# The first mixer of a two-block transformer kernel, planned by a clock of its chains' steps

### What does this kernel compute?

```python
def first_block(x, c, ...):              # x is 256 x 2048
    sh1, sc1, g1, sh2, sc2, g2 = split(silu(c) @ w_ada + b_ada)
    h = rms_norm(x) * (1 + sc1) + sh1
    proj = h @ w_in                      # 2048 x (1536 ret + 1984 rwkv + 3072 moba)
    ret_out  = retention(proj[ret])      # 4 heads, chunks of 128
    rwkv_out = rwkv7(proj[rwkv])         # 8 heads; low-rank codes -> decay, a, gate; recurrent in time
    moba_out = block_attention(proj[moba])  # 8 heads of 128
    x = x + g1 * (concat(ret_out, rwkv_out, moba_out) @ w_out)
    h = rms_norm(x) * (1 + sc2) + sh2    # needs sh2, sc2: the modulation "ffn"
    x = x + g2 * conv_glu_ffn(h)
# second_block: attention and pooling, branches, "@ w_o", then a 2048 -> 8192 -> 2048 MLP
```

### What was edited?

The mixers' chains no longer take a step every so many halves. Each step has two lengths in the plan, how long it holds TensorE and how long after it the next step of its chain is due; the plan keeps a time `now`, adds 1.45 us per half and each step's own length, and takes whichever step is due first. The order of groups becomes ret (3), moba's first half (3), codes, rwkv (3), moba's second half (3), `w_out` (4). The ret chains run before the rwkv units, in the buffers that both share. The loads of ret, rwkv, codes and moba are issued by SyncE and no longer by ScalarE. `w_out` runs two column groups at once: both take the six parts of ret and moba first, and both wait for rwkv's two parts afterwards. `w_o` of the second block runs two groups at once too, four parts of each and then the other four. `mods` keeps its period of three halves; while the plan waits for a chain it counts each jump of its clock as one half.

```diff
+    HALF = 1.45
     def __init__(self):
-        self.items, self.streams, self.passed, self.ticks = [], [], set(), 0
+        self.items, self.streams, self.passed, self.ticks, self.now = [], [], set(), 0, 0.0
...
+    def timed(self, name, steps, start):
+        s = {"name": name, "labels": [x[0] for x in steps], "steps": steps, "at": 0, "period": 0, "due": self.now + start}
+        self.streams.append(s)
...
+            if s["period"] == 0:
+                _, length, after = s["steps"][s["at"]]
+                self.now += length
+                s["due"] = self.now + after
...
+        self.now += self.HALF
         for s in list(self.streams):
-            if self.ticks % s["period"] == s["phase"]:
+            if s["period"] and self.ticks % s["period"] == s["phase"]:
                 self.step(s)
+        while True:
+            due = [s for s in self.streams if s["period"] == 0 and s["due"] <= self.now and self.can(s)]
+            if not due:
+                return
+            self.step(min(due, key=lambda s: s["due"]))
     def need(self, passed):
         while passed not in self.passed:
             assert self.streams, passed
-            for s in list(self.streams):
+            free = [s for s in self.streams if s["period"] == 0 and self.can(s)]
+            if free:
+                s = min(free, key=lambda s: s["due"])
+                if s["due"] > self.now:
+                    self.now = s["due"]
+                    self.ticks += 1
+                    for x in [x for x in self.streams if x["period"]]:
+                        if self.ticks % x["period"] == x["phase"]:
+                            self.step(x)
                 self.step(s)
+            else:
+                for s in list(self.streams):
+                    self.step(s)
+    def can(self, s):
+        label = s["labels"][s["at"]]
+        return not label.startswith("?") or label[1:] in self.passed
...
+    weights(ins["w_in_ret"], range(3), k_full)
+    weights(ins["w_in_moba"], [0, 2, 4], k_full)
     weights(ins["w_in_codes"], [0], k_full, RW_CODES)
     weights(ins["w_in_rkv"], range(3), k_full)
-    weights(ins["w_in_moba"], [0, 2, 4, 1, 3, 5], k_full)
-    weights(ins["w_in_ret"], range(3), k_full)
-    weights(ins["w_out"], range(4), [1, 2, 3, 0])
+    weights(ins["w_in_moba"], [1, 3, 5], k_full)
+    for g in (0, 2):
+        weights(ins["w_out"], [g, g + 1], [0, 2, 3])
+        weights(ins["w_out"], [g, g + 1], [1])
...
-    weights(ins["w_o_2"], range(4), k_full)
+    for g in (0, 2):
+        for k in ((0, 1), (2, 3)):
+            weights(ins["w_o_2"], [g, g + 1], k)
...
+    def open_product(act, width, freed_by, order):
+        x = {"act": act, "pair": turn[0] % 2, "order": list(order), "at": 0}
         turn[0] += 1
-        order = list(order or range(k_tiles // PART_KT))
-        for n, part in enumerate(order):
-            if before_last is not None and n == len(order) - HALVES:
-                before_last()
-            i = made["used"]
+        x["free"] = pair_freed[x["pair"]]
+        pair_freed[x["pair"]] = list(freed_by)
+        return x
+    def go_on(x, n_parts):
+        act, pair, order = x["act"], x["pair"], x["order"]
+        for n in range(x["at"], x["at"] + n_parts):
+            part, i = order[n], made["used"]
             while made["parts"] <= i:
                 make_part()
-            waits = list(ready[act, part]) + (pair_freed[pair] if n == 0 else [])
+            waits = list(ready[act, part]) + (x["free"] if n == 0 else [])
             halves[i] = (act, part, pair, n == 0, n == len(order) - 1, waits)
             for t in range(TT):
                 plan.do("half", i, t)
@@ -561,8 +606,13 @@
                     if pending:
                         plan.do(*pending.popleft())
                 plan.advance()
-        pair_freed[pair] = list(freed_by)
+        x["at"] += n_parts
...
-    CODES = ["zero"] + [f"{n}{t}" if n else "" for t in range(TT) for n in ("load", "", "shift", "act", "", "turn")]
+    CODES = [("zero", 0, 4)]
+    for t in range(TT):
+        CODES += [(f"load{t}", 0, 6), (f"shift{t}", 0, 2.5), (f"act{t}", 0, 2), (f"turn{t}", 0.9, 1)]
...
-        RWKV += [f"load{t}", "", f"shift{t}", f"lora{t}", "", f"decay{t}", "", f"turn{t}"]
-        RWKV += [f"pair{n}.{t}" for n in range(len(KINDS))] + [f"solve{t}"]
-        RWKV += [f"level{x}{y}.{t}" for x in range(1, 6) for y in "ab"]
-        RWKV += [f"chunk{c}{y}.{t}" for c in range(2) for y in "abc"] + [f"norm{t}", f"bonus{t}", f"out{t}"]
+        RWKV += [(f"load{t}", 0, 7), (f"shift{t}", 0, 2), (f"lora{t}", 1.0, 6), (f"decay{t}", 1.2, 8), (f"turn{t}", 2.2, 3)]
+        RWKV += [(f"pair0.{t}", 1.6, 1.5), (f"pair1.{t}", 1.6, 1.5), (f"pair2.{t}", 0.7, 2), (f"solve{t}", 0, 4)]
+        for x in range(1, 6):
+            RWKV += [(f"level{x}a.{t}", 0.9, 1.3), (f"level{x}b.{t}", 1.8 if x < 5 else 0.9, 2.2)]
+        for c in range(2):
+            RWKV += [(f"chunk{c}a.{t}", 2.0, 1.0), (f"chunk{c}b.{t}", 1.1, 1.0), (f"chunk{c}c.{t}", 4.0, 2.0 if c == 0 else 0)]
+        RWKV += [(f"norm{t}", 0, 6), (f"bonus{t}", 0, 6), (f"out{t}", 0.5, 0.5)]
...
+                l.wait_ge("fence.h", "codes.done1", "codes.turn1", f"ret{q}.stored", f"ret{q}.out", f"ret{q}.gated")
+                l.dma(u.par[:, :, :], ins["rwkv_par"].to_broadcast([P, 5 * RW_WIDTH]).rearrange("p (j n) -> p j n", j=5)[:, :, cc]).then_inc(*l(None, 16))
+            l.wait_ge("parked_rkv", [f"{n}.gated{t - 1}", f"{n}.out{t - 1}"] if t else None)
+            l.dma(u.cur[:, :, :], third(proj_rw[t * P + 1:(t + 1) * P + 1, 0:3 * RW_WIDTH])).then_inc(*l(None, 16))
...
-    RET = ["load", "", "turn", "score0", "value0", "score1", "value1", "", "out"]
+    RET = [("load", 0, 7), ("turn", 0.9, 1.5), ("score0", 0.8, 1.8), ("value0", 0.7, 0), ("score1", 0.8, 1.8), ("value1", 0.7, 8), ("out", 0.9, 1)]
...
-        l.wait_ge(f"rw{pair}.y_sum1.1", f"rw{pair}.y1.1", f"rw{pair}.state2.1", "parked_ret")
...
+        l.wait_ge("fence.h", "parked_ret")
...
-    MOBA = ["load0"]
+        st.wait_ge(f"ret{pair}.o_t")
+        st.dma(mixed_t[:, 2 * pair:2 * pair + 2, :], x["o_t"]).then_inc(*st(f"ret{pair}.stored", 16))
+    MOBA = [("load0", 0, 6)]
     for h in range(MB_HEADS):
-        MOBA += ["", f"turn{h}", f"score{h}"] + ([f"?moba_parked{(h + 1) // 4}", f"load{h + 1}"] if h + 1 < MB_HEADS else [""]) + [f"norm{h}", f"p_turn{h}", f"value{h}"]
+        MOBA += [(f"turn{h}", 0.5, 1.5), (f"score{h}", 0.9, 2)]
+        load = [(f"load{h + 1}", 0, 3)] if h + 1 < MB_HEADS else []
+        MOBA += load if h != 3 else []
+        MOBA += [(f"norm{h}", 0, 1.5), (f"p_turn{h}", 0.5, 1.5), (f"value{h}", 0.7, 0)]
+        MOBA += [("?moba_parked1", 0, 0), *load] if h == 3 else []
...
-    mixed_order = [2, 3, 4, 5, 6, 7, 0, 1]
+    mixed_order = [0, 1, 4, 5, 6, 7, 2, 3]
+    mixed_slot = lambda pair: mix_in[:, mixed_order.index(pair) % 4, :, :]
...
-    def residual(key, act, which, order=None, before_last=None):
-        for n in range(D // NW):
-            pair, done = product(act, KT, NW, [f"res_{key}.gated{n}"], order, before_last if n == 0 else None)
-            plan.do("residual", key, which, n, pair, done)
+    def residual(key, act, which, order, n_early, before_late):
+        for n in range(0, D // NW, 2):
+            both = [open_product(act, NW, [f"res_{key}.gated{m}"], order) for m in (n, n + 1)]
+            for x in both:
+                go_on(x, n_early)
+            if n == 0:
+                before_late()
+            for m, x in zip((n, n + 1), both):
+                pair, done = go_on(x, len(order) - n_early)
+                plan.do("residual", key, which, m, pair, done)
...
+    mb_q = MB_WIDTH // NW
+    def park_moba(half):
+        for j in range(3):
+            park("a", proj_mb, (j * mb_q + half) * NW, f"parked_moba{half}", "mix")
+        plan.passed.add(f"moba_parked{half}")
+    for j in range(3):
+        park("a", proj_ret, j * NW, "parked_ret", "mix")
+    for pair in range(RET_HEADS // 2):
+        plan.timed(f"ret{pair}", RET, 5)
+    park_moba(0)
+    plan.timed("moba", MOBA, 5)
     park("a", rw_rows, 3 * RW_WIDTH, "parked_codes", "mix", RW_CODES)
-    plan.stream("codes", CODES, 2, 1)
+    plan.timed("codes", CODES, 1)
     for j in range(3):
         park("a", rw_rows, j * NW, "parked_rkv", "mix")
     plan.need("codes.turn1")
+    for pair in range(RET_HEADS // 2):
+        plan.need(f"ret{pair}.out")
     for q in range(2):
-        plan.stream(f"rwkv{q}", RWKV, RW_PERIOD, q)
-    mb_q = MB_WIDTH // NW
-    for half in range(mb_q):
-        for j in range(3):
-            park("a", proj_mb, (j * mb_q + half) * NW, f"parked_moba{half}", "mix")
-        plan.passed.add(f"moba_parked{half}")
-        if half == 0:
-            plan.stream("moba", MOBA, 1)
-    for j in range(3):
-        park("a", proj_ret, j * NW, "parked_ret", "mix")
+        plan.timed(f"rwkv{q}", RWKV, 4)
+    park_moba(1)
     last_parked = parked["n"]
```

(170 more changed lines are left out.)

### What does the profiler show before the change?

How to read it: one execution, slowest core, us unless ns; L and a number is a source line. 1 busy time by engine, 2 the same in 40 slices (tenths; PEclk the granted TensorE clock), 3 DMA queues, 4 the chain that set the end, 5 groups by cost and what they waited for, 6 DMA issues and landing times.

```text
span 3546.1 us, 34538 instructions
## 1 busy us (share of the span) xinstructions
PE 3003.3 (85%) x13180; PEld 2392.6 (67%) x13180; DVE 2019.4 (57%) x1931; ACT 1365.6 (39%) x1674; POOL 2105.0 (59%) x812
## 2 busy tenths in 40 slices
PE   0486958977499989988988998777899899999998
PEld 0465847766378767767766786555677688888886
DVE  6455446445655596896877526767554453333334
ACT  1333233333254433433355443343433544444442
POOL 0474323356389787987877996444798544444443
PEclk9998979978699998999998998888999899999999
DMA  8585344366577665665665786544586575555553
GB/s 323 214 275 174 115 135 148 114 237 237 192 244 250 218 217 193 219 220 194 221 215 183 273 276 204 171 152 156 191 314 237 186 267 182 179 189 179 188 191 143
DMA packets 165574, 728.15 MB, mean 205 GB/s; under 512 B 17544, under 2 KB 48976, under 8 KB 104096
## 3 DMA queue, kind: packets, MB, share of 16 engines
q1 hardware_dynamic: 77344, 512.60, 39.8%
q10 hardware_dynamic: 87072, 212.11, 18.2%
q0 software_dynamic: 992, 1.23, 0.2%
HBM read 704.40 MB, written 21.47 MB: 205 GB/s over the span
## 4 chain that ended last, share of the span: by engine, by line
PE 57%; DVE 20%; DMA 7%; POOL 7%; issue 6%; ACT 3%; ACTq 2%; SPq 0%; DVEq 0%; POOLq 0%
PE psum L224 55%; DVE mod_acc L196 7%; POOL w_lo L184 6%; PE psum L236 2%; DMA raw<-w_ada 2%; DVE da_swapped L184 2%; ACTq L240 2%; DVE da_qk L184 1%; DMA mod_raw<-w_ada 1%; DVE first_mod_acc L196 1%; DVE ff_gat L196 1%; DVE rw_prev L184 1%; DVE x_res L184 1%; DVE ff_y L184 1%; DVE rw_mu L184 1%
## 5 line engine op out<-in xcount | busy, mean ns | idle before, releaser
L184 POOL TENSOR_TENSOR w_lo<-raw,w_hi 128x1024 fp32r<-128x1024 f32 (+1 forms) x754 | 2056.7, 2750 | 1181.9 <-ACT w_hi L221 1181.5
L221 ACT ACTIVATE w_hi<-raw 128x1024 fp32r<-128x1024 f32 (+1 forms) x880 | 923.7, 1056 | 1144.2 <-PE psum L224 959.5
L196 DVE SCALAR_TENSOR_TENSOR mod_acc<-mod_raw,vec_cols,mod_acc 128x1024 f32<-128x1024 f32 x360 | 865.3, 2404 | 342.1 <-DMA mod_raw<-w_mod 184.5
L224 PE MATMUL psum<-w_hi,act_a_hi 128*128 128x512 f32 (+1 forms) x2016 | 840.6, 417 | 61.4 <-POOL w_lo L184 46.2
L224 PE MATMUL psum<-w_lo,act_a_hi 128*128 128x512 f32 (+1 forms) x2016 | 815.4, 404 | 0.0
L224 PE MATMUL psum<-w_hi,act_a_lo 128*128 128x512 f32 (+1 forms) x2016 | 814.9, 404 | 0.0
L224 PEld LDWEIGHTS psum<-w_hi,act_a_hi 128*128 128x128 f32 x2016 | 392.5, 195 | 171.7 <-POOL w_lo L184 66.0
L224 PEld LDWEIGHTS psum<-w_hi,act_a_lo 128*128 128x128 f32 x2016 | 391.0, 194 | 94.8
L224 PEld LDWEIGHTS psum<-w_lo,act_a_hi 128*128 128x128 f32 x2016 | 392.7, 195 | 85.8
L184 DVE TENSOR_TENSOR w_lo<-raw,w_hi 128x1024 fp32r<-128x1024 f32 x126 | 154.4, 1226 | 370.0 <-ACT w_hi L221 369.6
L224 PE MATMUL psum<-w_hi,act_b_hi 128*128 128x512 f32 x640 | 269.7, 421 | 5.3 <-POOL w_lo L184 5.3
(11 more groups left out here) (332 smaller groups left out, 2914.5 us busy)
## 6 DMA issues: line engine op xcount, KB each, us to landing
raw<-w_ff SPq DMA_DIRECT2D x128, 1024.0 KB, 4.8
mod_raw<-w_mod ACTq DMA_DIRECT2D x192, 512.0 KB, 4.2
raw<-w_ffn_up SPq DMA_DIRECT2D x88, 1024.0 KB, 4.8
raw<-w_in SPq DMA_DIRECT2D x80, 1024.0 KB, 5.2
mod_raw<-w_ada ACTq DMA_DIRECT2D x128, 512.0 KB, 4.1
raw<-w_ffn_down SPq DMA_DIRECT2D x44, 1024.0 KB, 4.9
raw<-w_ada SPq DMA_DIRECT2D x32, 1024.0 KB, 6.7
raw<-w_in_moba SPq DMA_DIRECT2D x24, 1024.0 KB, 6.4
```

What stands on the lines that cost most here:

```text
L184: return NOTHING if self.e is None else self.e.tensor_tensor(o, a, b, op)
L196: return NOTHING if self.e is None else self.e.scalar_tensor_tensor(out=o, in0=a, scalar=s, in1=b, op0=op0, op1=op1)
L221: return NOTHING if self.e is None else self.e.activation(o, a, func, **kw)
L224: return NOTHING if self.e is None else self.e.matmul(o, a, b, start=first, stop=last)
```

### How fast was the old version?

| what | value |
|---|---|
| time, median of 3 runs (lowest to highest) | 3543.23 us (3541.31 to 3544.39) |
| the profiled execution's own time, its span | 3547.89 us, 3546.1 us |
| TensorE busy | 3003.3 us, 85% |
| GpSimd busy | 2105.0 us, 59% |
| VectorE busy | 2019.4 us, 57% |
| ScalarE busy | 1365.6 us, 39% |
| mean granted TensorE clock | 0.929 of full speed |

### What happened to the run time?

The kernel now needs 0.95% more time.

| what | before | after |
|---|---|---|
| median of 4 runs (lowest to highest) | 3543.81 us (3541.31 to 3544.94) | 3581.45 us (3573.74 to 3591.36) |
| ratio of the times, 95% interval | | 1.0095 [1.0066, 1.0124] |
| the profiled execution's own time, its span | 3547.89 us, 3546.1 us | 3573.74 us, 3571.9 us |
| TensorE busy | 3003.3 us | 3012.1 us |
| GpSimd busy | 2105.0 us | 2102.1 us |

The change made the kernel slower by 0.95%, about 34 us by the ratio. The profiled execution is the fastest of the four after, so its 26 us are the low end of the loss. 24 of them are there when the first mixer ends. Behind it larger amounts cancel: in this trace the feed-forward stage took 16 us less than before (926 against 942 us), attention's products 13 us more and the branches with `w_o` 4 us more.

The account below looks back on a forecast made before the run. It bounded the first mixer by GpSimd-paced products plus TensorE's small matmuls, a floor near 600 us against 760 us. Gains and losses, 40 + 10 + 40 + 30 - 30 - 5 = 85 us, gave 3458 us, range 3405 to 3520 us.

Parts of the forecast that it names:

- The sign: Whole kernel: forecast to get faster, chance 0.88; within 0.2% 0.03, slower 0.09.
- the one on rwkv: First mixer: rwkv chains, now beside three groups and twelve `w_out` parts, about 99 us of products, add 30 us idle.
- Ret out of the way, 40 us: End of first mixer: ret chains holding up `w_out` from 775 to 819 us now run under other products, about 40 us.
- Rwkv's load, 10 us: First mixer: the 10.4 us for rwkv's load behind a busy ScalarE queue mostly go, summed as 10 us.
- Short waits and clock, 40 + 30 us: First mixer: moba's and rwkv's short-step waits partly go, perhaps 40 us with clock; denser work before the modulation, perhaps 30.
- The floor named for the stage: First mixer: 374 us of GpSimd-paced products and about 250 us of small matmuls, floor near 600 us against 760.
- New idle time before `w_out`, -30 us: Before `w_out`'s rwkv parts: 99 us of products beside some 170 us of rwkv's own matmuls, 30 us new idle time.
- The case of a chain as long as before: First mixer: rwkv chains keep 480 us, stage ends near 1000 us, kernel near 3630 us; slower given 0.09.
- SyncE's weight loads behind the chain loads, -5 us: SyncE's queue: fewer and denser fillers make weight loads wait behind chain loads, a cost taken as 5 us.
- The modulation behind `w_out`, unchanged: Behind `w_out`: the wait for the modulation, last row at 951 us against `w_out`'s end at 913 us, stays.
- `w_o` two groups at once, 0 to 5 us: `w_o`: running two at once is worth 0 to 5 us, not entered in the sum.

### Why was the prediction wrong?

It forecast 3458 us, 85 us less than before; the kernel took 3581 us, 0.95% more. The sign is wrong. The step that failed is the one on rwkv: its chains were to fit beside 99 us of products for 30 us of new idle time, while denser work won 40 us of short waits and 30 us of clock.

**The main cause.** The rwkv chains are squeezed: by the new order and by the plan's clock, about half as many products stand between their steps as before. The products are counted in parts (two k-tiles of weights for one column group, split by GpSimd in 2.75 us; two halves of matmuls each). From the load of rwkv's projected rows to its last store:

| | before | after |
|---|---|---|
| length | 469 us | 414 us |
| parts of weights split in it | 62 | 33 |
| mean granted clock | 0.87 | 0.77 |
| rest of the mixer, from 154 us to its end | 292 us | 371 us |

The stretch got 55 us shorter and lost 29 parts, which must run elsewhere. At GpSimd's 2.75 us a part these need about 80 us, and the rest of the mixer took 79 us more. The balance is the 24 us by which the mixer ended later.

The runs bear this out for the old order: with the clock's placing alone the kernel took 1.88% more time and had 41 parts beside rwkv; with only rwkv's steps put back to their old period it took 0.37% more, had 62 parts again, and the mixer's end went from 942 back to 911.5 us. For the changed kernel no single run gave the time back. With the new order, the loads on SyncE and two groups of `w_out` at once, but all periods as before, it still took 0.66% more, with 35 parts at a clock of 0.78. So either way of squeezing seems to be enough by itself; no run undid both in the changed kernel.

**Ret out of the way, 40 us.** Forecast: the ret chains, which held up `w_out` at the end, run for nothing under the products of moba and the codes. Half right. Ret's stores were issued at 267 us instead of 817 us, and the mixer's rest behind rwkv's last store fell from 188 to 92 us. But the wait at `w_out` changed hands: its first groups now stand still for moba's last head until 752 us and for rwkv until 847 us. The forecast priced the chain that goes and not fully the one that takes its place.

**Rwkv's load, 10 us.** Forecast: the 10.4 us of this load "behind a busy ScalarE queue" mostly go. These 10.4 us were the load's own time from issue to landing. TensorE's wait for it stayed, 11.9 us after and 14.7 us before, and on SyncE the second tile's loads held back a block of `w_out` and, through it, the start of moba's second half, for which TensorE stood 23.6 us. With the loads back on ScalarE it stood 22.9 us there.

**Short waits and clock, 40 + 30 us.** This step failed. Stretches in which TensorE was busy 59 to 67 us of 100 were read as room that a denser plan would fill. (The floor named for the stage, near 600 us, is 624 us by its own terms, 374 + 250.) The plan had only the same 17 groups to fill it with, so denser in one place is barer in another: from 660 to 752 us, while the plan waits for moba's second half, GpSimd split one part of weights and one of `w_out`'s input (two instructions, 3.23 us):

```profile
660.00:752.00 92.00, 53.54 (x341) 46.70 (x342) 59.56 (x110) 32.89 (x69) 3.23 (x2) 0.76 0.22 68
```

From 150 us to the mixer's end, by the starts of the matmuls (a gap under 0.9 us counted to the matmul before it, a longer one as standing), TensorE stood for 167 us after and 148 us before, and the small matmuls took 206 us and not 186 us, while the products took 416 us and not 430 us. That is some 19 us more of standing and 20 us more for the small matmuls, of which 310 started at the lower clock and not 165. The forecast needed both to shrink.

**New idle time before `w_out`, -30 us.** The right worry, and the smaller part of it. The forecast put 99 us of products and 170 us of rwkv's own matmuls beside the chains and 30 us of idle time, which amounts to chains of some 300 us. The products came out as forecast (33 parts, 91 us), but the stretch took 414 us. The case of a chain as long as before (480 us, kernel at 3630 us) was held to be the less likely one; the truth lies between.

**Too short lengths.** The plan's list is too fast for the chains. Counted in the plan of the changed kernel, 262 us of its clock pass between the first and the last step of rwkv; the trace has 429 us from the first load's issue (418.7 us, for buffers that are free) to the last store. The list gives a load 7 us; the two units' first loads were issued from 418.7 to 456.8 us, 14 us of it waiting for the last parked rows. No run tried longer lengths, so that they are the reason for the packing is argued and not shown.

**SyncE's weight loads behind the chain loads, -5 us.** The wait grew as forecast, but no run shows a cost: the loads on SyncE alone made the old kernel 0.2% faster, and taken back to ScalarE alone in the changed kernel they brought nothing (1.0127 with them on ScalarE, 1.0095 without).

**The modulation behind `w_out`, unchanged.** About right: TensorE's longest wait for it is 38.4 us after and 33.0 us before.

**`w_o` two groups at once, 0 to 5 us.** Right at its low end, as far as single traces tell. With the tick count equal, the stretch from the last load of the second `w_in` to the first of the MLP took 202.4 us with pairs and 203.4 us before.

What is open: how much of the changed kernel's 0.95% belongs to its clock and how much to its order; within the 0.66% measured for order, SyncE's loads and pairs together, what the pairs of `w_out` do; what the issuing of rwkv's loads costs on either queue; and why two ticks cost the old kernel 0.7% in its second block.

### What carries over to other kernels?

When chains are threaded through a stream of big products, count the products that stand beside each chain, before and after: moving a chain's steps closer together wins the chain's time and loses the products', which must run somewhere else. Check the lengths that a planner believes against the trace first (here 262 us in the plan's clock, 429 us in the trace), since a clock that runs too fast packs what should be spread. In the old order a fixed, slow period for rwkv was the better plan (0.37% against 1.88% more time), with 123 halves of products between its first and last step and not 80; in the new order, with few products left beside rwkv, the same period didn't save it. And hold fixed what hangs on a count: a shift by two of the steps of side work cost 0.7%, as much as some of the effects looked for.

### What did the runs show of the hardware?

TensorE's clock fell to half while the engine was issuing without a gap. In the changed kernel, within one run of rwkv's small matmuls, equal pairs start 0.22 us apart up to 796 us and 0.43 us apart from 797 us on, and the products behind them start 0.43 us apart too, where 0.235 us is the median of this trace at the full clock:

```profile
795.38 0.38 PE L224 MATMUL psum<-rw_prev,rows_in 64*128 64x64 f32 x2
795.60 0.38 PE L224 MATMUL psum<-rw_cur,rows_in 64*128 64x64 f32 x2
...
797.60 0.63 PE L224 MATMUL psum<-rw_cur,rows_in 64*128 64x64 f32 x2
798.02 0.63 PE L224 MATMUL psum<-rw_prev,rows_in 64*128 64x64 f32 x2
...
802.33 0.63 PE L224 MATMUL psum<-w_hi,act_a_lo 128*128 128x512 f32 x1
802.76 0.63 PE L224 MATMUL psum<-w_hi,act_a_hi 128*128 128x512 f32 x1
```

From 762 to 833 us no two matmuls in a row start more than 0.6 us apart. The stretches around the fall, again in the changed kernel, show a full busy column beside a granted clock of 0.65 and 0.50, which is mostly and then wholly the 1.2 GHz level:

```profile
780.00:800.00 20.00, 20.00 (x96) 17.67 (x97) 2.81 (x8) 0.38 (x1) 0.00 (x0) 0.65 0.01 1
800.00:820.00 20.00, 20.00 (x75) 17.13 (x73) 9.02 (x21) 3.19 (x5) 2.38 (x1) 0.50 0.08 26
```

The Trainium skill, in "TensorE: Matmul & The Clock Gate", Part 1, has the same two levels, and says that "the default state is throttled, and activity releases the throttle"; its table gives an idle engine as what leads back to 1.2 GHz. Here the two levels agree, but the trace differs in the cause: the clock fell with no idle time that the starts of the matmuls show, and the measurement decides. Over the whole stretch of the rwkv chains the clock stood at 0.87 and 0.88 in two kernels with 62 parts of products in it, and at 0.80, 0.78 and 0.77 in three with 41, 35 and 33. A second trace of the changed kernel's mixer has 0.73 with 33 parts, so single values spread by some 0.04.

A load of 256 KB in rows of 1 KB (`rwkv_g_up`) held its issuing queue for 4.1 to 4.3 us on ScalarE and 4.3 to 7.4 us on SyncE, while a weight block of 1024 KB mostly took 0.33 us to issue. Moving such loads to the other queue moved this cost and did not shrink it:

```profile
L240 SPq DMA_DIRECT2D x_res<-rwkv_g_up x2: 4605/5996/7388, 437.9 to 628.6; - x2
L240 SPq DMA_DIRECT2D rows_in<-rwkv_g_up x2: 4278/4280/4283, 452.5 to 644.7; - x2
```
